# Streamed matmul tiles packed at a step of 1024 bytes, each stage at a place of its own within 1024 bytes

## The diff under test

UH and UL are declared later, behind RS, with a pad of 32 bytes ahead of them. `packed` gives a view of such a buffer with tiles of S = 256 columns without gaps, from a given element on. The second MLP's H tiles and U in all stages of 256 columns use such views. Pads in front of O and F, and the small RBX moved from ahead of X to behind it, place the other streamed tiles. By its description each stage's tiles then start at another multiple of 64 within 1024 bytes (128, 0, 960, 640, 832). The order of the instructions, their sizes and their waits stay. By the declared sizes, H and F of the kernel before start at the same place within 1024 bytes: M, MM2, PI, PH and PL, 22 x 1024 bytes, lie between.

```diff
         X = sb("X", [128, 8, T])
-        UH = sb("UH", [128, 8, T], f32r)
-        UL = sb("UL", [128, 8, T], f32r)
...
         RS = sb("RS", [128, 3 * len(ROOTED)])
+        sb("PAD0", [128, 8])
+        UH = sb("UH", [128, 8, T], f32r)
+        UL = sb("UL", [128, 8, T], f32r)
+
+        def packed(buf, n, at):
+            return buf[:, :, :].rearrange("p j t -> p (j t)")[:, at:at + n * S].rearrange("p (j t) -> p j t", t=S)
+
+        UHS, ULS = packed(UH, 8, 80), packed(UL, 8, 80)
...
+        HH[1], HL[1] = packed(HH[1], 32, 48), packed(HL[1], 32, 48)
...
-            h, l = (U2H, U2L) if layer == 0 and j < 4 else (UH, UL)
+            h, l = (UHS, ULS) if layer else (U2H, U2L) if j < 4 else (UH, UL)
...
-        uh, ul = (lambda k: UH[:, k, 0:S]), (lambda k: UL[:, k, 0:S])
+        uh, ul = (lambda k: UHS[:, k, 0:S]), (lambda k: ULS[:, k, 0:S])
...
         CY = [sb(f"CY{i}", [128, S], scope=sc) for i in range(4)]
+        sb("PAD1", [128, 32], scope=sc)
         OH_, OL_ = sb("OH", [128, 8, S], f32r, scope=sc), sb("OL", [128, 8, S], f32r, scope=sc)
...
             sc = ExitStack()
+            sb(f"PAD2{layer}", [128, 208], scope=sc)
             FH.append(sb(f"FH{layer}", [128, 22, S], f32r, scope=sc))
...
         HOT = sb("HOT", [33, 384], scope=sc)
-        RBX = sb("RBX", [33, 8], scope=sc)
...
         QS = sb("QS", [128, 8, 2], scope=sc)
+        RBX = sb("RBX", [33, 8], scope=sc)
```

More of the change, by code:

```diff
@@ L1901, in enter_scalar @@
                     a.wait_ge("x2", st, j)
-                    split_hi(a, (st, j), UH[:, j, 0:S], X_(j), g(gain, j))
+                    split_hi(a, (st, j), UHS[:, j, 0:S], X_(j), g(gain, j))
                 square(a, st, 0, p, X[:, 2 * p:2 * p + 2, NM:T], S)
@@ L1926, in enter_vector @@
                 for j in (2 * p, 2 * p + 1):
-                    split_lo(v, (st, j), UL[:, j, 0:S], X_(j), g(gain, j), UH[:, j, 0:S])
+                    split_lo(v, (st, j), ULS[:, j, 0:S], X_(j), g(gain, j), UHS[:, j, 0:S])
             dve_split(v, ahead)
@@ L1973, in scalar_conv @@
                     a.wait_ge("res", "mlp1", j)
-                    split_hi(a, ("sc", j), UH[:, j, 0:S], X_(j), g("gpm0", j))
+                    split_hi(a, ("sc", j), UHS[:, j, 0:S], X_(j), g("gpm0", j))
                 square(a, "sc", 0, p, X[:, 2 * p:2 * p + 2, NM:T], S)
@@ L2011, in conv_parts @@
             for j in js:
-                split_lo(v, ("sc", j), UL[:, j, 0:S], X_(j), g("gpm0", j), UH[:, j, 0:S])
+                split_lo(v, ("sc", j), ULS[:, j, 0:S], X_(j), g("gpm0", j), UHS[:, j, 0:S])
         def vector_conv(v):
@@ L2456, in value @@
                         k = 4 * half + kw
-                        for p, (x, hw) in enumerate(((UH, 1), (UL, 1), (UH, 0))):
+                        for p, (x, hw) in enumerate(((UHS, 1), (ULS, 1), (UHS, 0))):
                             ins = t.e.matmul(PS[:, b, 0:256], x[:, k, 128 * i:128 * i + 128], part(n, hw, kw, 0, 256),
@@ L2523, in output @@
                     t.wait_ge("wl", n0 + x)
-                    for p, (hw, u) in enumerate(((1, UH), (1, UL), (0, UH))):
+                    for p, (hw, u) in enumerate(((1, UHS), (1, ULS), (0, UHS))):
                         ins = t.e.matmul(PS[:, b, 0:S], part(n0 + x, hw, k, 0, 128), u[:, k, 0:S],
@@ L2628, in normed @@
                 a.wait_ge("gs")
-                a.e.activation(UH[:, h:h + n, 0:S], src, ACT.Copy, scale=GS).then_inc(*a.mark("uh", "dif", h))
+                a.e.activation(UHS[:, h:h + n, 0:S], src, ACT.Copy, scale=GS).then_inc(*a.mark("uh", "dif", h))
             for s in range(8):
@@ L2757, in normed @@
                 v.wait_ge("uh", "dif", h)
-                v.e.scalar_tensor_tensor(out=UL[:, h:h + n, 0:S], in0=src, scalar=GS, in1=UH[:, h:h + n, 0:S].bitcast(f32),
+                v.e.scalar_tensor_tensor(out=ULS[:, h:h + n, 0:S], in0=src, scalar=GS, in1=UHS[:, h:h + n, 0:S].bitcast(f32),
                                          op0=ALU.mult, op1=ALU.subtract).then_inc(*v.mark("ul", "dif", h))
```

## The computation

```python
# first block, two layers (272 tokens)
z   = rmsnorm(h, mix_norm[0]) @ w_in[0]            # gated linear recurrence and latent attention
h   = h + concat(o_a, o_b) @ w_out[0]              # layer 0; layer 1: windowed pool, 4 groups of 256
h   = h + relu(rmsnorm(h, mlp_norm[l]) @ w_mlp_up[l])**2 @ w_mlp_down[l]      # 1024 -> 4096 -> 1024
x   = h[:, 16:]                                     # 256 tokens from here
# second block, two layers (256 tokens)
gb, gc, u = split(rms_norm(x, g) @ w_sc_in, 3); mix = (gb * conv(gc * u)) @ w_sc_out   # layer 0
mix = diff_attention(rms_norm(x, g), k, v, ...) @ w_o                                   # layer 1
x   = x + rms_norm(mix, g)
gate, up = split(conv(rms_norm(x, g) @ w_ffn_up[l]), 2)                       # 1024 -> 2 x 2816
x   = x + rms_norm((silu(gate) * up) @ w_ffn_down[l], g)                      # 2816 -> 1024
x   = x + rms_norm(sigmoid(rms_norm(x, g) @ w_ple_gate[l]) * (p[l] @ w_ple_proj[l]), g)
```

## Where the time went without the edit

| what | value |
|---|---|
| measured time | 1258.41 us |
| span of the profiled execution | 1257.4 us |
| PE busy, matmuls | 1230.4 us, 98%, 10110 |
| DVE, ACT busy | 899.8 us (72%), 738.2 us (59%) |
| chain that ended last, by engine | PE 84%, DVE 7%, ACT 6%, DMA 2% |
| the same, by line | L368 68%, L413 7% |
| DMA | 205.51 MB, mean 163 GB/s |

### Its profile

One profiled execution on the slowest core, in us unless ns is written; L12 is line 12 of the kernel. 1 busy time (PEld: TensorE's weight loads), 2 busy tenths in 40 slices (PEclk: granted clock), 3 DMA queues, 4 the chain that ended last, 5 costly groups with the idle time before them and its releaser, 6 DMA issues.

```text
span 1257.4 us, 24316 instructions
## 1 busy us (share of the span) xinstructions
PE 1230.4 (98%) x10110; PEld 1205.3 (96%) x10110; DVE 899.8 (72%) x1544; ACT 738.2 (59%) x1258; POOL 18.6 (1%) x36
## 2 busy tenths in 40 slices
PE   9999999999999999999999999999999999999997
PEld 8999799999999999999999999999889899999997
DVE  6976576664446876444876899956787768999656
ACT  6872466664445865334555766655766766665655
POOL 1120000000000000000000000000000000000000
PEclk9999999999999999999999999999899999999999
DMA  7232045555452755553753666473374236656630
GB/s 280 85 121 99 34 168 180 182 175 181 164 176 85 231 188 185 184 185 112 237 194 112 197 196 191 152 249 124 120 235 151 89 119 198 192 192 182 219 139 34
DMA packets 59753, 205.51 MB, mean 163 GB/s; under 512 B 6739, under 2 KB 9340, under 8 KB 59516
## 3 DMA queue, kind: packets, MB, share of 16 engines
q1 hardware_dynamic: 57536, 201.21, 48.0%
q10 hardware_dynamic: 2108, 2.75, 0.7%
HBM read 202.87 MB, written 1.06 MB: 162 GB/s over the span
## 4 chain that ended last, share of the span: by engine, by line
PE 84%; DVE 7%; ACT 6%; DMA 2%; issue 1%; ACTq 0%; DVEq 0%; SPq 0%
PE PS L368 68%; PE PS L413 7%; PE PS L380 2%; DVE WL L353 2%; ACT WH L346 2%; DMA RAW<-wpack 1%; PE PS L462 1%; PE PS L2458 1%; ACT EE L2616 1%; PE PS L520 1%; ACT L532 1%; DMA X<-xin 1%; DVE X L1913 1%; PE PS L2525 0%; PE PS L697 0%
## 5 line engine op out<-in xcount | busy, mean ns | idle before, releaser
L353 DVE TENSOR_TENSOR WL<-RAW,WH 128x1024 fp32r<-128x1024 f32 (+2 forms) x387 | 460.9, 1196 | 210.8 <-ACT WH L346 210.2
L346 ACT ACTIVATE WH<-RAW 128x1024 fp32r<-128x1024 f32 (+2 forms) x387 | 392.1, 1033 | 218.8 <-PE PS L368 184.2
L368 PE MATMUL PS<-UH,WH 128*128 128x256 f32 (+1 forms) x1464 | 415.3, 284 | 6.1 <-DVE WL L353 3.7
L368 PE MATMUL PS<-UL,WH 128*128 128x256 f32 (+1 forms) x1464 | 414.3, 283 | 0.0
L368 PE MATMUL PS<-UH,WL 128*128 128x256 f32 (+1 forms) x1464 | 414.2, 283 | 0.0
L368 PEld LDWEIGHTS PS<-UH,WH 128*128 128x128 f32 x1464 | 276.0, 189 | 7.4 <-issue 3.4
L368 PEld LDWEIGHTS PS<-UH,WL 128*128 128x128 f32 x1464 | 276.4, 189 | 0.0
L368 PEld LDWEIGHTS PS<-UL,WH 128*128 128x128 f32 x1464 | 274.6, 188 | 0.0
L368 PE MATMUL PS<-HL,WH 128*128 128x272 f32 (+1 forms) x512 | 145.8, 285 | 0.0
L368 PE MATMUL PS<-HH,WH 128*128 128x272 f32 (+1 forms) x512 | 145.6, 284 | 0.0
L368 PE MATMUL PS<-HH,WL 128*128 128x272 f32 (+1 forms) x512 | 145.4, 284 | 0.0
(11 more groups left out here) (414 smaller groups left out, 2070.4 us busy)
## 6 DMA issues: line engine op xcount, KB each, us to landing
RAW<-wpack SPq DMA_DIRECT2D x361, 512.0 KB, 4.1
RAW<-wpack SPq DMA_DIRECT2D x18, 384.0 KB, 3.5
RAW<-wpack SPq DMA_DIRECT2D x6, 256.0 KB, 2.7
C<-cst SPq DMA_DIRECT2D x1, 1072.0 KB, 5.9
HB<-bias_rows ACTq DMA_DIRECT2D x1, 1024.0 KB, 5.3
out<-X SPq DMA_DIRECT2D x4, 256.0 KB, 2.3
X<-xin SPq DMA_DIRECT2D x2, 272.0 KB, 5.9
X<-xin ACTq DMA_DIRECT2D x2, 272.0 KB, 5.9
```

The source lines that it names most:

```text
L346: a.e.activation(WH[n % NH][:, 0:w], RAW[n % NR][:, 0:w], ACT.Copy).then_inc(*a.mark("wh", n))
L353: v.e.tensor_tensor(WL[n % NH][:, 0:w], RAW[n % NR][:, 0:w], WH[n % NH][:, 0:w].bitcast(f32), ALU.subtract).then_inc(*v.mark("wl", n))
L368: ins = t.e.matmul(o, part(n, hw, kw, a, b), x(kx), start=first and not i and not p, stop=last and i == len(kcs) - 1 and p == 2)
```

## Forecast, written ahead of the run

TensorE, 98% busy, was taken to set the pace. U's 4.4 us and H's 1.2 us, less perhaps 0.5 us kept by waits, made about 5 us: 1258.4 to 1253.4 us, 8 times in 10 between 1249 and 1258.5.

## Timing with the edit

Change in run time: +0.79%.

The changed kernel takes 1268.55 us (median of 4 runs, 1267.2 to 1269.63) against 1257.96 us for the kernel before in the same comparison; the ratio is 1.0079 (95% interval 1.0067 to 1.0092). It is slower by about 10 us. The profiled span went from 1257.4 to 1266.5 us.

A forecast was written before the change was run, and what follows sets the result against it.

The forecast's parts named there:

- TensorE sets the pace and only the pitch can change: Where the change acts, TensorE is busy 98% of the span; nothing is removed, so only the back-to-back matmul pitch can change.
- F is packed and quicker than H by 1.5 ns, both start at the same place, so the step is what costs: F's 117.3 ns against H's 118.8 was laid to H's step of 1088 bytes; H's 768 matmuls should gain 1.2 us.
- F, O and X are only moved within 1024 bytes: 0 us: Tiles of F, O and X, packed already and only moved within 1024 bytes, were to change the time by 0 us.
- U gains 1.0 ns, 4.4 us: U products of 256 columns, some 4,400 in all, were to gain 1.0 ns each by packing, 4.4 us.
- The strongest way to the other side: the place could be worse, 1 ns on 5,500 matmuls, 1264 us: Place within 1024 bytes, not step, sets U's and F's pitch; 1 ns lost gives 1264 us; any slower result had 0.08.
- Only products of 256 columns stand in the sum: The summed gains were U's 256-column products, 4.4 us, and H's 768, 1.2 us; no other product was given a change.

## Looking back

### Why the prediction was wrong

The forecast was 1253.4 us, and the kernel got slower, to 1268.55 us. Main cause: the change put the streamed tiles of U and F at the same place within 256 bytes (128) as the weight blocks that TensorE loads while it streams, and there a matmul of 256 columns starts every 120.0 ns, instead of a mean of 118.2 for U and 117.3 for F. With the weight buffers moved 96 bytes on within 256 and no streamed tile moved, F fell to 117.3 ns and U to 117.3 to 118.5 ns, and the kernel took 1257.5 us; with weights and tiles put together again at another place, 32, it took 1268.9 us and the streamed U, H and F went at 120.0 ns. Below, *pitch* is the time from one matmul's start to the next one's, and *distance* the place of the streamed tile minus that of the weight block, modulo 256 bytes: 0 for U and F after the change, 160 for F before.

- *TensorE sets the pace and only the pitch can change.* Right: matmuls, bytes and the clock stayed, and the pitches times their counts give 10.8 us of loss, of which 9.1 us reach the profiled span.
- *F is packed and quicker than H by 1.5 ns, both start at the same place, so the step is what costs.* This is the step that failed. H starts at F's place, but its 32 tiles then wander through four places, at means of 117.3 to 119.7 ns; the comparison shows F's place against a mixture, not a step of 1024 against one of 1088 bytes. A step of 1024 bytes with both operands at one place gave 120.0 ns. Even with all tiles packed at F's old place, the kernel took 1257.1 us, ratio 0.9993 to the kernel before (0.9982 to 1.0004): packing at that place gained nothing that can be measured in all. H did fall to 117.3 ns there, as the argument had it, but U's mean went only from 118.2 to 118.0 ns, for some stages went at 118.7 ns.
- *F, O and X are only moved within 1024 bytes: 0 us.* Wrong: F cost 2.8 us, at 120.0 for 117.3 ns. The term was put at nothing though the change moves F from 32 to 128 within 256 bytes, onto the place of the weights.
- *U gains 1.0 ns, 4.4 us.* It lost 1.6 ns, 7.5 us. A step of 1088 bytes takes U through four distances; packing puts all tiles of a stage on one, for better or worse. With every stage streamed from another place, and over all kernels, stages at one distance ran from 113.4 to 120.0 ns, with most near the 118.2 of the mixture, so one place chosen without its relation to the weights is a draw. Of the 4,400 matmuls counted, 192 (the values) stream the weights and load U; they slowed as well, from 117.9 to 119.7 ns.
- *The strongest way to the other side: the place could be worse, 1 ns on 5,500 matmuls, 1264 us.* This named the true mechanism, short of one half: that the place counts against the weights. Its size was too small, for the two groups lost 1.6 and 2.7 ns, and a slower kernel was given a chance of only 0.08.
- *Only products of 256 columns stand in the sum.* Others changed too: the 32 bytes ahead of the moved buffers shifted the first MLP's tiles of 272 columns, from 125.27 to 126.10 ns, 0.6 us. With the weight buffers moved on they are back at 125.28.

The page "TensorE: Matmul & The Clock Gate" of the Trainium skill, section "Back-to-back issue gap", says that the spacing of matmuls is set by the load of weights and the matmul together; the pitch here, 113 to 120 ns for 256 columns, agrees in that it changed when the weights alone were moved. The same page, section "Step-by-step: what each phase is for", says that loading the next weights takes no SBUF read bandwidth from the running matmul, for the two have ports of their own. The runs here differ: with the weights moved and the streamed tiles left where they were, F went from 120.0 to 117.3 ns and U from 119.9 to a mean of 117.6, so the load and the stream are not independent for float32r tiles of this size, and the measurement decides.

What stays open is the mechanism inside: that the weight load and the stream meet in the same part of the memory is an inference from the distances. The records of the loads fit it at distance 0 alone, and by little. The weight loads of the first and second F stages, by tile (duration ns min/median/max), are in the kernel after

```profile
L376 PEld LDWEIGHTS PS<-FH,WH x352: 192/192/192, 807.3 to 1223.6; 128*128 128x128 f32 x176
```

and in the kernel before

```profile
L368 PEld LDWEIGHTS PS<-FH,WH x352: 187/188/192, 802.2 to 1214.7; 128*128 128x128 f32 x176
```

With weights and tiles together at 32 they are 192 ns again. But at distance 96, where the pitch is 120.0 ns too, a load takes about 188 ns, as at all the others.

Why distance 160 has two levels (117.3 and 118.7 ns) and 192 several (113.4 to 117.8 ns) was not settled. Nor was it why wandering tiles do not keep the pitch of their distance: in the kernel before, H was at a mean of 118.9 ns, 0.5 to 0.8 ns above the mean of its four distances, and U's tiles at distance 0 went at 118.0 ns (first FFN) and not at 120.0. So the pitch of a distance holds for a stage that lies at it with all its tiles, and no sum for a mixture can be made from it.

### What to carry to other kernels

Where TensorE alternates loads of 128 weight columns with short streams, the addresses of both operands belong to the tuning: compute each streamed tile's start minus the weight block's, modulo 256 bytes, and keep a stage of packed tiles off 0 and 96, which cost 120.0 ns here against 116.7 at 32. No kernel here had all its stages at 32; the two with U and F at 160 came out level with the wandering tiles of the kernel before, so a gain has to be measured. A comparison of two stages with different strides says nothing on the stride until the starts of all tiles are listed. A small buffer put in anywhere moves everything behind it, so look at the distances in the stages that were not meant to change too.

### What the runs showed of the hardware that was not expected

- The pitch of back-to-back float32r matmuls with 256 columns and a weight load each runs from 113.4 to 120.0 ns at a granted clock of 1.00. The distance of the two buffers modulo 256 bytes decides most of it; at distances 160 and 192 the same distance gave different pitches.
- At distance 0 the pitch has no spread at all: 120 ns in 1054 of 1056 intervals behind F matmuls, with VectorE busy or idle. At distance 160 F repeats a fixed cycle of 15 matmuls. There are two such cycles at 160, of 1760 and 1780 ns, so the pitch is 117.3 ns in one stage and 118.7 in another of the same execution.
- At 272 columns the distances that are odd multiples of 32 bytes gave a mean of 125.3 ns for the first MLP's H tiles, which wander in steps of 64, and the even multiples 126.1 ns.
- The kernels at distance 160 scatter more than the changed one: 1255.1 to 1260.95 us with the streamed tiles moved to F's old place (10 runs), 1253.52 to 1260.47 us with the weights moved (10), against 1267.2 to 1269.63 us (4). That more or fewer stages fall into the slower cycle would fit, but only one execution of each was traced.
